# A two-layer encoder trunk: the first weights in pairs with shift and scale, and a router on x without normalisation

**Profile.** The page is one execution under the profiler, slowest core; times in us unless marked ns, Lnnn a source line. Parts: engine busy times, 40 slices in busy tenths (PEclk is TensorE's granted clock), DMA queues, the critical chain, the costliest instruction groups (busy, mean ns, idle before and its releaser), DMA issues.

```text
span 1070.7 us, 13295 instructions
## 1 busy us (share of the span) xinstructions
PE 1033.4 (97%) x5148; PEld 861.0 (80%) x5148; DVE 902.1 (84%) x888; ACT 656.7 (61%) x548; POOL 126.6 (12%) x92
## 2 busy tenths in 40 slices
PE   2999999999999999999999999999999999999997
PEld 1998886787888888888868898998788888888885
DVE  6988769878989989898876688677789998999986
ACT  4833355435777777777755443345567776777774
POOL 0174012000000000001002344412000000000100
PEclk9999999999999999999999999999999999999999
DMA  9967888671999989999946764747449999899992
GB/s 370 419 267 310 318 336 348 268 293 40 361 385 376 388 314 398 374 365 398 404 190 286 321 256 184 290 168 303 171 172 376 357 401 372 325 393 364 391 380 84
DMA packets 48290, 335.01 MB, mean 313 GB/s; under 512 B 5467, under 2 KB 5723, under 8 KB 8802
## 3 DMA queue, kind: packets, MB, share of 16 engines
q1 hardware_dynamic: 46786, 329.38, 78.4%
q0 software_dynamic: 576, 1.60, 0.8%
q10 hardware_dynamic: 864, 3.15, 0.7%
HBM read 330.41 MB, written 4.19 MB: 313 GB/s over the span
## 4 chain that ended last, share of the span: by engine, by line
PE 86%; DVE 7%; DMA 3%; ACT 2%; issue 2%; POOL 0%; SPq 0%; DVEq 0%; POOLq 0%
PE ps L694 32%; PE ps L414 19%; PE ps L719 16%; PE ps L499 9%; DMA ring<-stream_dram 3%; DVE ring L1253 2%; PE ps L608 2%; DVE w_low L302 2%; PE ps L473 1%; PE ps L704 1%; PE ps L861 1%; PE ps L480 1%; ACT w_high L294 1%; PE ps L552 1%; PE ps L664 0%
## 5 line engine op out<-in xcount | busy, mean ns | idle before, releaser
L302 DVE TENSOR_TENSOR w_low<-ring,w_high 128x2048 fp32r<-128x2048 f32 x260 | 605.3, 2337 | 95.5 <-ACT w_high L294 93.1
L294 ACT CAST w_high<-ring 128x2048 fp32r<-128x2048 f32 x260 | 496.1, 1913 | 205.7 <-DMA ring<-stream_dram 49.7
L694 PE MATMUL ps<-w_high,h_high 128*128 128x512 f32 x504 | 158.3, 395 | 0.0
L694 PE MATMUL ps<-w_high,h_low 128*128 128x512 f32 x504 | 156.0, 391 | 0.0
L694 PE MATMUL ps<-w_low,h_high 128*128 128x512 f32 x504 | 135.1, 390 | 0.0
L694 PEld LDWEIGHTS ps<-w_low,h_high 128*128 128x128 f32 x504 | 94.6, 188 | 20.4
L694 PEld LDWEIGHTS ps<-w_high,h_low 128*128 128x128 f32 x504 | 94.6, 188 | 20.1
L694 PEld LDWEIGHTS ps<-w_high,h_high 128*128 128x128 f32 x504 | 92.0, 188 | 17.4
L719 PE MATMUL ps<-w_high,piece_high 128*128 128x512 f32 x256 | 80.2, 392 | 0.0
L719 PE MATMUL ps<-w_high,piece_low 128*128 128x512 f32 x256 | 79.6, 390 | 0.0
L1171 POOL TENSOR_TENSOR ada_acc<-ada_acc,ring 128x1024 f32<-128x1024 f32 x16 | 52.2, 3260 | 228.5 <-DVE ada_acc L1242 160.2
(11 more groups left out here) (221 smaller groups left out, 1340.1 us busy)
## 6 DMA issues: line engine op xcount, KB each, us to landing
ring<-stream_dram SPq DMA_DIRECT2D x308, 1024.0 KB, 7.3
y_kept_dram<-scratch ACTq DMA_DIRECT2D x6, 512.0 KB, 8.1
rows<-gate_bias_dram SPq DMA_DIRECT2D x4, 512.0 KB, 9.4
x<-x_dram SPq DMA_DIRECT2D x1, 1024.0 KB, 9.8
out_dram<-xn SPq DMA_DIRECT2D x4, 256.0 KB, 2.4
area<-decay_dist_dram SPq DMA_DIRECT2D x1, 512.0 KB, 13.0
rows<-final_g_dram SPq DMA_DIRECT2D x1, 512.0 KB, 4.1
const<-const_dram SPq DMA_DIRECT2D x1, 384.0 KB, 12.2
```

The lines of the kernel that those rows point to most:

```text
L294: act.copy(w_high[:, m % SPLIT], ring[:, n % RING]).then_inc(high_ready, 1)
L302: dve.tensor_tensor(w_low[:, m % SPLIT], ring[:, n % RING], w_high[:, m % SPLIT].bitcast(F32), ALU.subtract).then_inc(low_ready, 1)
L694: last = pe.matmul(ps[:, 2 * (e % 2) + h, :], a[:, k, (g % 2) * P:(g % 2 + 1) * P], w[:, m % SPLIT, kc, h * 512:(h + 1) * 512], start=(k = ...
```

**Starting point.**

| what | before |
|---|---|
| median of the timed runs | 1073.83 us |
| the profiled execution, its own time | 1072.72 us |
| its span in the trace | 1070.7 us |
| TensorE busy | 1033.4 us (97%) |
| VectorE busy | 902.1 us (84%) |
| ScalarE busy | 656.7 us (61%) |
| GpSimd busy | 126.6 us (12%) |
| bytes moved, mean rate | 335.01 MB, 313 GB/s |
| chain that ended last, by engine | PE 86%, DVE 7%, DMA 3% |

**Computes.**

```python
def _rmsnorm(x, g):
    xf = x.astype(jnp.float32)
    y = xf * lax.rsqrt(jnp.mean(xf * xf, axis=-1, keepdims=True) + EPS)
    return (y * g.astype(jnp.float32)).astype(x.dtype)
...
    scores = jax.nn.sigmoid((t @ router_w).astype(jnp.float32))
    biased = scores + router_b.astype(jnp.float32)
...
    c_act = jax.nn.silu(c)
    for i in range(DEPTH):
        mod = c_act @ w_ada[i] + b_ada[i]
        sh1, sc1, g1, sh2, sc2, g2 = [m[:, None, :] for m in jnp.split(mod, 6, axis=-1)]
        h = _rmsnorm(x, norm_g[i, 0]) * (1 + sc1) + sh1
...
        x = x + g1 * y
        h = _rmsnorm(x, norm_g[i, 1]) * (1 + sc2) + sh2
        x = x + g2 * _grouped_moe(h, router_w, router_b, moe_w_gate_up[i], moe_w_down[i])
```

**Change tried.** The stream now begins with four triples: a granule of the shift, one of the scale, one dense granule. The scale's granules are laid out by input row, and TensorE sums them with silu(c) as the moving vector of one column (`scale_columns`, 16 products a granule). Shift and scale are stored for two column blocks at a time, and each pair of blocks of h is made as soon as its own pair is there. x is loaded ahead of the stream. In front of the experts, x itself is turned and goes into the router with weights scaled by (1 + scale) * norm_g; the factor 1/rms and the shift's share of the logits come in afterwards, on VectorE. VectorE no longer subtracts the tokens' low parts; GpSimd does. The number of products on a constant there changes from 9, 1, 5 and 2 to 3, 1, 8 and 3, and the five ahead of the first dense granule go. The gate sum of the last job moves ahead of the last dense granule of its mixer.

```diff
-    plan += ada((0, 1))
-
-    dense(24 + 8, ada(range(2, 8)), (4, 6, 8, 10, 12, 13, 14, 15, 16, 17, 18, 19, 20, 21, 22, 23) + 4 * (26,) + (27, 28, 29, 30))
+    for kp in range(4):
+        plan += [("ada", 0, kp), ("ada", 1, kp), ("dense", m)]
+        m += 1
+
+    dense(20 + 8, ada(range(2, 8)), (0, 2, 4, 6, 8, 9, 10, 11, 12, 13, 14, 15, 16, 17, 18, 19) + 4 * (22,) + (23, 24, 25, 26))
...
+        router_scaled = area[:, 7936:8192].rearrange("p (w k e) -> p w k e", w=2, k=KC)
...
+        def taken(job, kp):
+
+            return (4 * (job - 1) if job else 0) + kp + 1
...
+                elif kind[1] == 1:
+                    sp.wait_ge(ada_pe, kind[2] + 1)
                 else:
-                    sp.wait_ge(ada_dve, 4 * kind[1] + kind[2] + 1)
+                    sp.wait_ge(ada_dve, taken(kind[1], kind[2]))
...
-            load(0)
-            load(1)
             sp.dma_start(x[:, :, :], x_in.rearrange("(t p) n -> p t n", p=P)).then_inc(x_in_s, 16)
-            for n in range(2, N_OF[M_MOE[0]] + RING):
+            for n in range(N_OF[M_MOE[0]] + RING):
                 load(n)
 
-                if n == 4:
+                if n == 0:
                     sp.dma_start(const[:, 0:P], const_in[:, 0:P]).then_inc(const_s, 16)
-                elif n == 9:
+                elif n == 11:
                     sp.dma_start(const[:, P:], const_in[:, P:]).then_inc(tables_s, 16)
                     sp.dma_start(area[:, 4096:5120], decay_in).then_inc(decay_s, 16)
-                elif n == 10:
+                elif n == 14:
...
+            def scale_columns(kp, bank):
+
+                n = ADA_OF[1, kp]
+                wait_landed(pe, n)
+                weights = ring[:, n % RING].rearrange("p a n -> p (a n)").rearrange("p (k n) -> p k n", k=KC)
+                for half in range(2):
+                    for k in range(KC):
+                        last = pe.matmul(ps[:, bank, half:half + 1], weights[:, k, half * P:(half + 1) * P], c_act[:, k:k + 1],
+                                         start=(k == 0), stop=(k == KC - 1), skip_group_check=True)
+                last.then_inc(ada_pe, 1)
...
+                if m < 3:
+                    pe.wait_ge(h_high_s, 2)
+                    pe.wait_ge(h_dve, 2)
+                    scale_columns(m + 1, 4)
...
+            def turn_x(layer):
+
+                for t in range(TT):
+                    pe.wait_ge(x_ready, 2 * TT * layer + t + 1)
+                    for k in range(KC):
+                        last = pe.transpose(ps[:, 4 * layer + k // 2, (k % 2) * SEQ + t * P:(k % 2) * SEQ + (t + 1) * P],
+                                            x[:, t, k * P:(k + 1) * P], ident)
+                        if t == TT - 1 and k % 2:
+                            last.then_inc(xn_turned, 1)
+
+            def spread_router_bias(layer):
+
+                pe.wait_ge(router_ready, layer + 1)
+                pe.matmul(ps[:, 6, 0:KC * N_EXPERTS], ones[:, :], router_scaled[:, 1, :, :].rearrange("p k e -> p (k e)"),
+                          start=True, stop=True).then_inc(bias_spread, 1)
...
+            pe.wait_ge(c_ready, 1)
+            scale_columns(0, 2)
             pe.wait_ge(const_s, 16)
             turn_xn(0)
-            pe.wait_ge(ada_dve, 7)
-            keep_going(0, 5, c_row)
...
+                logits_bank, place_bank, idle_bank = (4, 5, 7) if layer == 0 else (0, 1, 3)
                 if layer:
                     pe.wait_ge(gate_stored, 4)
-                for k in range(KC):
-                    pe.wait_ge(h_act if k < 4 else h_dve, (4 * layer if k < 4 else 12 * layer + KC) + k % 4 + 1)
-                    last = pe.matmul(ps[0:N_EXPERTS, 4, 0:SEQ], router_w[:, k, :], h_moe[:, k, :], start=(k == 0), stop=(k == KC - 1))
+                keep_going(7, 3)
+                turn_x(layer)
+                keep_going(idle_bank, 1)
+                for pair in (0, 2, 1, 3):
+                    pe.wait_ge(h_act if pair < 2 else h_dve, (2 * layer if pair < 2 else (KC + 2) * layer + KC) + pair % 2 + 1)
+                    for k in (2 * pair, 2 * pair + 1):
+                        last = pe.matmul(ps[0:N_EXPERTS, logits_bank, 0:SEQ], router_scaled[:, 0, k, :], h_moe[:, k, :],
+                                         start=(k == 0), stop=(k == KC - 1))
                 last.then_inc(logits_done, 1)
-                keep_going(7, 1)
-                pe.wait_ge(scores_by_expert, layer + 1)
+                pe.wait_ge(raw_taken, layer + 1)
                 for t in range(TT):
-                    last = pe.transpose(ps[:, 5, (t + 1) * N_EXPERTS:(t + 2) * N_EXPERTS], scratch[0:N_EXPERTS, 0, t * P:(t + 1) * P],
-                                        ident[0:N_EXPERTS, 0:N_EXPERTS])
+                    last = pe.transpose(ps[:, place_bank, (t + 1) * N_EXPERTS:(t + 2) * N_EXPERTS],
+                                        scratch[0:N_EXPERTS, 0, t * P:(t + 1) * P], ident[0:N_EXPERTS, 0:N_EXPERTS])
                 last.then_inc(scores_ready, 1)
-                keep_going(7, 5)
+                keep_going(idle_bank, 8)
...
+                    if n == 11:
+                        sum_gate(11, 4)
+                        spread_router_bias(1)
...
-            sum_gate(11, 4)
...
+            for pair in range(4):
+                act.wait_ge(pair_stored, pair + 1)
+                act.wait_ge(xn_turned, pair + 1)
+                for k in (2 * pair, 2 * pair + 1):
+                    act.activation(h_high[:, k, :], ps[:, 4 + k // 2, (k % 2) * SEQ:(k % 2 + 1) * SEQ], ACT.Identity,
+                                   scale=mod[:, 0, 1, k:k + 1], bias=mod[:, 0, 0, k:k + 1]).then_inc(h_high_s, 1)
+                if pair:
+                    step(pair)
...
+                act.activation(warm[:, stage:stage + 1], eps[:, :], ACT.Sqrt)
+                root_of(stage, 0)
+                for pair in range(2):
+                    act.wait_ge(xn_turned, 4 * stage + pair + 1)
+                    act.copy(h_moe[:, 2 * pair:2 * pair + 2, :],
+                             ps[:, 4 * layer + pair, :].rearrange("p (k n) -> p k n", k=2)).then_inc(h_act, 1)
+                root_of(stage, 1)
+                act.activation(warm[:, 4:5], eps[:, :], ACT.Sigmoid)
+                high_tokens(0)
+                act.wait_ge(logits_ready, layer + 1)
+                act.activation(rt[:, 15, :], rt[:, 14, :], ACT.Sigmoid).then_inc(sigmoid_done, 1)
+                high_tokens(1)
...
+            def low_tokens(layer):
+
+                for t in range(TT):
+                    pool.wait_ge(xn_high_s, TT * layer + t + 1)
+                    pool.tensor_tensor(xn_low[:, t, :], xn[:, t, :], xn_high[:, t, :].bitcast(F32), ALU.subtract).then_inc(xn_low_s, 1)
...
+            def scale_router(layer):
+
+                dve.wait_ge(columns_stored, 4 * layer + 2)
+                for to, which in ((0, 3), (1, 2)):
+                    ins = dve.tensor_tensor(router_scaled[:, to, :, :], router_w,
+                                            mod[:, layer, which, :].unsqueeze(2).to_broadcast([P, KC, N_EXPERTS]), ALU.mult)
+                ins.then_inc(router_ready, 1)
+
+            def sum_router_bias(layer):
+
+                dve.wait_ge(bias_spread, layer + 1)
+                link(dve.tensor_reduce(router_bias[:, :], ps[:, 6, 0:KC * N_EXPERTS].rearrange("p (k e) -> p e k", k=KC), AX_X, ALU.add))
...
+            def store_pair(kp):
+
+                two = slice(2 * kp, 2 * kp + 2)
+                dve.wait_ge(ada_dve, kp + 1)
+                link(dve.tensor_tensor(mod[:, 0, 0, two], mod_sums[:, two], b_ada[:, 0, SH1, two], ALU.add))
+                dve.wait_ge(ada_pe, kp + 1)
+                link(dve.scalar_tensor_tensor(mod[:, 0, 1, two], ps[:, 4 if kp else 2, 0:2], 1.0, b_ada[:, 0, SC1, two],
+                                              ALU.add, ALU.add))
+                dve.tensor_tensor(mod[:, 0, 1, two], mod[:, 0, 1, two], norm_g[:, 0, 0, two], ALU.mult).then_inc(pair_stored, 1)
+
+            def h_pair(pair):
+
+                dve.wait_ge(h_high_s, 2 * pair + 2)
+                for k in (2 * pair, 2 * pair + 1):
+                    dve.tensor_scalar(h_ret[:, k, :], ps[:, 4 + k // 2, (k % 2) * SEQ:(k % 2 + 1) * SEQ],
+                                      mod[:, 0, 1, k:k + 1], mod[:, 0, 0, k:k + 1], ALU.mult, ALU.add).then_inc(h_dve, 1)
+                two = slice(2 * pair, 2 * pair + 2)
+                dve.wait_ge(h_dve, 2 * pair + 2)
+                dve.tensor_tensor(h_low[:, two, :], h_ret[:, two, :], h_high[:, two, :].bitcast(F32), ALU.subtract)\
+                   .then_inc(h_low_s, 1)
+
+            dve.wait_ge(c_row_ready, 1)
+            add_ada(0, 0)
+            scale_x(0)
+            store_pair(0)
+            step(0)
+            h_pair(0)
...
-            add_ada(0, 2)
-            for t in range(TT):
-                dve.wait_ge(std_ready, t + 1)
-                dve.reciprocal(rstd[:, t:t + 1], std[:, t:t + 1]).then_inc(rstd_ready, 1)
-            add_ada(0, 3)
```

(168 more changed lines are left out.)

28 lines of the change are left out of this document (15 added, 13 removed).

**Predicted.** TensorE was taken to set the end nearly everywhere, through its first dense granule's time and its standstill at two handoffs. Start 6.5, first handoff 1, second 2.5: 1073.8 - 6.5 - 1 - 2.5 = 1063.8 us; predicted 1064, range 1058 to 1070.

**Effect.** New time over old: 1.0171, so slower.

The changed kernel takes 1092.75 us (median of four runs, 1090.96 to 1093.67) against 1074.01 us before: 1.0171 times as long, 95% interval 1.0152 to 1.0190. It is slower by 18.7 us, where 10 us faster had been forecast. The profiled execution took 1093.67 us, its span is 1091.9 us against 1070.7 us.

A forecast was written before the change was run, and what follows sets the result against it.

The forecast's parts named there:

- the first dense granule lands near 14 us: Start of the kernel: with triples in the stream, the first dense granule was to land near 14 us.
- the prediction's idea of an earlier start: Start: TensorE's chain waited for the stream until 29.81 us; triples were to bring its first dense granule near 14 us.
- the first stage becomes bound by the stream, so that the scale's sums fit into TensorE's waits: First four dense granules: the stream sets the pace, and sums of 16 products of about 0.22 us fit TensorE's waits.
- The fourth dense granule, foreseen near 38 us: First stage: the fourth dense granule, twelfth of the stream, was to land near 38 us.
- The clock, foreseen only as the way to a slower kernel: First four granules: halved TensorE clock adds 23 us, perhaps 8 hidden; with GpSimd 3 us late, near 1082 us; slower 0.05.
- the 6.5 us forecast: Start: the fifth dense granule was to begin near 49 us instead of 55.6, a gain of 6.5 us.
- GpSimd ends about when the selection is ready: Handoffs: GpSimd's low parts, about 3.3 us a tile, two in a row, were to end about when the selection is ready.
- the first gather comes 1 us earlier and the second 2.5 us: Handoffs: two VectorE subtractions leave the first's path, 1 us; turning no longer waits behind products and gate sum, 2.5 us.

**Why the prediction was wrong.**

The main cause of the slower time is the new start: with the old start put back and all else as changed, the kernel took 1079.95 us in place of 1092.75, 12.8 us less. The second is GpSimd's subtraction at the handoffs: without it the changed kernel took 1083.49 us, 9.3 us less. Beside these two runs the kernel before took 1072.16 us, beside the changed kernel 1074.01 us; set against it each time, the start costs about 11 us and the subtraction 7.4 us, each known to some 3 us, together 18.4 of the 18.7 us lost. In the traces the start's loss is 9.2 us at the fifth dense granule, mostly through TensorE's lower clock, and 5.9 us more up to the first scores.

**That the first dense granule lands near 14 us.** The landing was close, since ScalarE split it from 15.28 us, but the first dense product came at 23.02 us. Ahead of it TensorE had the first sum of the scale (6.96 us, from 12.90 us) and the turning of the normalised x (3.52 us). The first sum is twice as long as the 3.5 us that 16 products of 0.22 us make; it took 7.06 us with 64 columns too, and the runs do not show why. Even so this is 9.3 us earlier than before; the prediction's idea of an earlier start was right.

**That the first stage becomes bound by the stream, so that the scale's sums fit into TensorE's waits.** This is the step that failed. TensorE waited for the stream only ahead of the first sum. The fourth dense granule, foreseen near 38 us, had its load issued at 36.7 us and landed 4.8 us later, but ScalarE came to split it only at 56.25 us, and between 32 and 64 us TensorE had work for 31.61 of 32 us. Three sums of 3.5 to 4.5 us, 11.5 us in all, stand between the first four granules, each in front of the pair of h that the next granule needs. A product in them cost 0.22 us at its shortest, as foreseen; what was missed is that the program puts these sums between the granules on TensorE itself, so they lengthen its own path. Cut to two of sixteen products, they let the fifth granule begin at 58.77 us in place of 64.78, and the 7.2 us of waits that then came up were for ScalarE's splits and not for the stream.

**The clock, foreseen only as the way to a slower kernel.** Products on one moving column and a halved clock were the prediction's own way to a slower kernel, sized at 23 us over the first four granules and left out of its sum. The granted clock fell to 0.80 from 32 to 64 us, and the dense products of the first four granules took some 6 us longer (with the splits ahead of the pair, where nothing waits, 40.6 us pass from the first to the fifth granule; less 11.4 us of sums and 23.0 us of dense work at the full clock, 6.2 us are left). With 64 equal columns in place of one in the sums, and the splits ahead of the pair, the clock was 1.00, and the fifth granule began at 56.47 us against 63.61 with one column; the whole kernel gained 4.9 us (1085.94 against 1090.83). At the full clock the sums alone use up the earlier start (56.47 against 55.60 us before). So the 6.5 us forecast could not have come from this order of work, and of the 9.2 us lost at the fifth granule most, 7.1 us, came back when only the columns were widened.

**After the fifth granule the prediction had no term.** The first mixer loses 5.9 us more up to its first scores. TensorE's wait for GpSimd's gate sum is 2.95 us of that, and the sum and the scores behind it, at a lower clock, take 7.10 us in place of 5.17. The loss is there whenever the new start is, at whatever time the fifth granule begins (50.5 us pass in the changed kernel, 50.9 us with the clock at 1.00, 48.7 us with the splits ahead), and not with the old start (44.6 us). GpSimd's products of decay matrices end 0.5 us after the fifth granule begins before the change, and 6.6 us after. The timelines of GpSimd, first of the kernel before, then after:

```profile
53.76 2.37 POOL L1190 TENSOR_TENSOR xn<-xn,scratch 128x512 f32<-128x512 f32 x1 [1.54 <-ACT scratch L963]
```

```profile
69.21 2.18 POOL L1261 TENSOR_TENSOR xn<-xn,scratch 128x512 f32<-128x512 f32 x1 [1.24 <-ACT scratch L1024]
```

Both wait for ScalarE. Cutting GpSimd's products to 8 columns changed nothing that can be measured (1090.87 us). What the traces suggest is that ScalarE's exponentials, which ran from 42 to 54 us among the first four granules before, come after the fourth split now, from 58.16 us, and push GpSimd's later work and the gate sum behind them. The lead of the exponentials' table load over the fifth granule goes with the loss: 14.8 us before the change and 15.7 us with the old start put back, where 44.6 us pass, 8.4 us where 48.7 pass, and 6.0 to 6.6 us in the other five kernels with the new start, where 49.5 to 50.9 pass. Moving them alone was not tried, so this stays open.

**That GpSimd ends about when the selection is ready, and that the first gather comes 1 us earlier and the second 2.5 us.** This failed too. GpSimd did end in time, at 267.7 us, before the group of each token was known at 269.7 us. What was missed is what it does to VectorE meanwhile: two small operations took 1.71 and 2.25 us instead of about 0.2 us, each ending as a subtraction of GpSimd's ended. Without GpSimd's work they took 0.19 and 0.18 us. The two gathers then come 1.9 and 3.1 us sooner after the addition to x than before the change, so a gain of about the forecast size is there only with that work left out; with GpSimd's work they come 3.3 and 1.1 us later. The Trainium skill, "SBUF — State Buffer", section "Who interferes with whom", says that a VectorE instruction with two inputs in SBUF contends with a GpSimd instruction that reads SBUF. The trace agrees: the two stretched operations have both inputs in SBUF, while the scaling of x by a column, run when GpSimd had begun, kept its 0.73 us.

**What to carry to other kernels.**

Before work is moved onto the engine that sets the end, look whether its waits are still there once the change has shortened them: the sums were to fill waits for the stream, and after its first sum TensorE had none left. A start that brings the first product forward by 9 us gains nothing if equally long work is put between the next products; time the last product of the stage, not the first. A long operation moved to GpSimd is not off the path merely because its own result is in time: look at which small operations of VectorE run beside it.

**What the runs showed of the hardware.**

With TensorE busy for 32.00 of 32 us in both runs, the granted clock of that stretch was 0.79 with sums on one moving column and 1.00 with 64 equal columns, at the same number of products; a sum of 32 passes took 3.5 us at the higher clock with 64 columns, no more than with one column at its shortest (3.47 us). The clock also fell with hardly any sums, to 0.57 from 40 to 48 us, after TensorE had stood still for 4.55 us. The runs do not show by which rule the clock is granted. A VectorE addition of 128x32 elements, 0.19 us alone, took 1.70 us beside a GpSimd subtraction of 128x1024, and a 128x16 maximum took 2.25 us in place of 0.18.
